# Twenty-four-matmul blocks turned into sixteen-matmul blocks in two places of a two-part transformer kernel

### What is the reference?

```python
def hybrid_layer(x, ...):
    h = rms_norm(x, norm_g)
    proj = jnp.einsum('btd,de->bte', h, w_in)
    q, k, v, gate_a, u_b, gate_b, q_idx, k_idx, w_idx, merge = jnp.split(proj, ...)
    ...
    attn = indexer_sparse_attention(q, k, v, q_idx, k_idx, w_idx, k_top)
    y_a = jnp.einsum('bte,ed->btd', attn * silu(gate_a), w_a)
    ...
    g_a, g_b = jnp.split(jax.nn.sigmoid(merge), 2, axis=-1)
    return x + jnp.einsum('btd,de->bte', g_a * y_a + g_b * y_b, w_out)
```

```python
def short_conv_branch(b_gate, c_gate, v, conv_w, w_out):
    return (b_gate * causal_dwconv(c_gate * v, conv_w)) @ w_out
...
merged = jax.nn.sigmoid(g_a) * y_a + jax.nn.sigmoid(g_b) * y_b
```

### What does the change do?

The last eight merge blocks of the second layer and all eight blocks of the mixer's first output product become wide. The two halves are multiplied by one VectorE operation over 512 columns and added by a second one. For the merge gates the sum goes to the SBUF tile `K.mg`, ScalarE's tanh reads it there, and the bank is free after the sum and no longer after the tanh.

```diff
+    def scaled_sum(e, K, kind, b, dst):
+        l, o = K.l, main.at(kind, K.l, b)[:, 0:2 * S].rearrange("p (a s) -> p a s", a=2)
+        e.wait_ge(*product.of(kind, l, b))
+        e.wait_ge(*row_ready(K.N))
+        e.tensor_tensor(o, o, K.N.row[:, META:T].unsqueeze(1).broadcast_to([128, 2, S]), ALU.mult).then_inc(
+            *v_step.done("both", kind, l, b))
+        e.wait_ge(*v_step.of("both", kind, l, b))
+        e.tensor_reduce(dst, main.at(kind, l, b)[:, 0:2 * S].rearrange("p (a s) -> p s a", a=2), AX, ALU.add).then_inc(
+            *v_out.done(kind, l, b))
+
+    def merge_wide(K, b):
+        return K.l > 0 and b < 8
...
-    def tanh_of(e, K, kind, b, dst):
+    def tanh_of(e, K, kind, b, dst, src=None):
         e.wait_ge(*v_out.of(kind, K.l, b))
-        e.activation(dst, bank_of(K, kind, b), ACT.Tanh, scale=0.5).then_inc(*s_step.done(kind, K.l, b))
+        e.activation(dst, bank_of(K, kind, b) if src is None else src, ACT.Tanh, scale=0.5).then_inc(*s_step.done(kind, K.l, b))
...
         for b in (*range(8, 16), *range(8)):
-            block(e, ("mg", l, b), "w_in", l, 2760 + 128 * b, K.x_q, K.nq, by=s_step)
+            block(e, ("mg", l, b), "w_in", l, 2760 + 128 * b, K.x_q, K.nq, by=v_out if merge_wide(K, b) else s_step,
+                  wide=merge_wide(K, b))
             tick(side)
...
-            scaled(e, K, "mg", b)
+            if merge_wide(K, b):
+                if b == 0:
+                    e.wait_ge(*piece.of("ix", l, 1, 7))
+                scaled_sum(e, K, "mg", b, K.mg[:, b, K.q0:T])
+            else:
+                scaled(e, K, "mg", b)
...
-            block(e, ("oa", b), "w_oa", 0, 128 * b, srca, S)
+            block(e, ("oa", b), "w_oa", 0, 128 * b, srca, S, wide=True, lead=(b == 0))
             tick(side)
...
-            e.scalar_tensor_tensor(x, x, 1.0, main.at("oa", b)[:, 0:S], ALU.add, ALU.mult).then_inc(*v_out.done("oa", b))
+            o = main.at("oa", b)[:, 0:2 * S]
+            y = o.rearrange("p (a s) -> p a s", a=2)
+            e.scalar_tensor_tensor(y, x.unsqueeze(1).broadcast_to([128, 2, S]), 1.0, y, ALU.add, ALU.mult).then_inc(
+                *v_step.done("both", "oa", b))
+            e.wait_ge(*v_step.of("both", "oa", b))
+            e.tensor_reduce(x, o.rearrange("p (a s) -> p s a", a=2), AX, ALU.add).then_inc(*v_out.done("oa", b))
```

More of the change, by code:

```diff
@@ L1526, in layer_scalar @@
                 e.wait_ge(*piece.of("ix", l, 1, 7))
-            tanh_of(e, K, "mg", b, K.mg[:, b, K.q0:T])
+            tanh_of(e, K, "mg", b, K.mg[:, b, K.q0:T], K.mg[:, b, K.q0:T] if merge_wide(K, b) else None)
             tick(side)
```

### What did one profiled run look like?

The page is one execution under the profiler, slowest core; times in us unless marked ns, Lnnn a source line. Parts: engine busy times, 40 slices in busy tenths (PEclk is TensorE's granted clock), DMA queues, the critical chain, the costliest instruction groups (busy, mean ns, idle before and its releaser), DMA issues.

```text
span 1212.9 us, 22031 instructions
## 1 busy us (share of the span) xinstructions
PE 1203.6 (99%) x8521; PEld 1116.2 (92%) x8521; DVE 623.2 (51%) x1415; ACT 739.8 (61%) x1395; POOL 976.9 (81%) x772
## 2 busy tenths in 40 slices
PE   9999999999999999999999999999999999999998
PEld 8999999999998888889999999998889988888886
DVE  6585555765645444312944678752555235444411
ACT  6556756566757666545646888874357347666642
POOL 4775678876679999898789667789899749898795
PEclk9999999999999999999999999999999999999999
DMA  7443445444445555555466555555556535655552
GB/s 253 168 157 125 155 140 187 161 159 137 150 155 200 191 190 187 179 191 191 157 204 213 181 170 183 185 172 191 173 193 225 172 106 175 208 190 181 186 191 104
DMA packets 60057, 213.38 MB, mean 176 GB/s; under 512 B 6672, under 2 KB 6960, under 8 KB 59824
## 3 DMA queue, kind: packets, MB, share of 16 engines
q1 hardware_dynamic: 57600, 207.74, 50.9%
q10 hardware_dynamic: 2352, 4.23, 1.4%
HBM read 210.86 MB, written 1.08 MB: 175 GB/s over the span
## 4 chain that ended last, share of the span: by engine, by line
PE 97%; DVE 1%; DMA 1%; ACT 0%; issue 0%; SPq 0%; DVEq 0%
PE bank L395 23%; PE bank L366 16%; PE bank L368 16%; PE bank L367 16%; PE bank L398 12%; PE bank L1610 2%; PE bank L1609 2%; PE bank L1611 2%; PE bank L955 1%; PE bank L1047 1%; PE bank L2063 1%; PE bank L2426 1%; PE bank L2428 1%; PE bank L2427 1%; PE bank L2478 1%; PE bank L2456 1%
## 5 line engine op out<-in xcount | busy, mean ns | idle before, releaser
L325 POOL TENSOR_TENSOR wlo<-raw,whi 128x512 fp32r<-128x512 f32 x768 | 976.7, 1304 | 223.1 <-ACT whi L317 222.2
L317 ACT ACTIVATE whi<-raw 128x1024 fp32r<-128x1024 f32 x387 | 405.1, 1053 | 55.5 <-DMA raw<-w_dram 26.1
L366 PE MATMUL bank<-xx,whi 128*128 128x256 f32 (+1 forms) x1216 | 352.0, 289 | 0.0
L368 PE MATMUL bank<-xx,wlo 128*128 128x256 f32 (+1 forms) x1216 | 343.4, 282 | 0.0
L367 PE MATMUL bank<-xx,whi 128*128 128x256 f32 (+1 forms) x1216 | 343.4, 282 | 0.0
L366 PEld LDWEIGHTS bank<-xx,whi 128*128 128x128 f32 x1216 | 228.7, 188 | 2.8 <-issue 1.5
L367 PEld LDWEIGHTS bank<-xx,whi 128*128 128x128 f32 x1216 | 229.2, 188 | 1.3 <-issue 1.0
L368 PEld LDWEIGHTS bank<-xx,wlo 128*128 128x128 f32 x1216 | 228.6, 188 | 0.0
L395 PE MATMUL bank<-xx,whi 128*128 128x512 f32 x768 | 193.3, 393 | 0.0
L395 PEld LDWEIGHTS bank<-xx,whi 128*128 128x128 f32 x768 | 137.5, 188 | 24.7
L366 PE MATMUL bank<-yy,whi 128*128 128x256 f32 (+1 forms) x390 | 113.3, 291 | 0.0
(11 more groups left out here) (317 smaller groups left out, 1601.3 us busy)
## 6 DMA issues: line engine op xcount, KB each, us to landing
raw<-w_dram SPq DMA_DIRECT2D x387, 512.0 KB, 3.2
ar<-sums_dram ACTq DMA_DIRECT2D x16, 256.0 KB, 4.0
h<-x_dram SPq DMA_DIRECT2D x4, 272.0 KB, 5.9
ar<-mem_dram SPq DMA_DIRECT2D x1, 1024.0 KB, 7.0
out_dram<-ar SPq DMA_DIRECT2D x4, 256.0 KB, 2.2
cst<-con_dram SPq DMA_DIRECT2D x1, 789.0 KB, 7.8
ar<-fin_dram SPq DMA_DIRECT2D x1, 512.0 KB, 5.8
cst<-con_dram SPq DMA_DIRECT2D x1, 134.0 KB, 7.3
```

The source lines that it names most:

```text
L317: e.activation(whi[:, i % NSPL, :], raw[:, i % NRAW, :], ACT.Copy).then_inc(*whi_done.done(i))
L325: return e.tensor_tensor(wlo[:, q, c0:c1], raw[:, i % NRAW, c0:c1], whi[:, q, c0:c1].bitcast(F), ALU.subtract)
L366: e.matmul(o, wh, both[:, 0, :], start=(i == 0), stop=False)
L368: m = e.matmul(o, wl, both[:, 0, :], start=False, stop=(i == len(feed) - 1))
```

### How fast was the old version?

| what | value |
| --- | --- |
| median of three runs | 1215.28 us (1215.26 to 1217.26) |
| profiled execution, its own time / its span | 1214.78 / 1212.9 us |
| TensorE busy | 1203.6 us, 99% |
| VectorE / ScalarE / GpSimd busy | 623.2 / 739.8 / 976.9 us |
| TensorE's share of the chain that ended last | 97% |
| granted TensorE clock | 0.999 of full |
| last eight merge blocks of layer two, and the side steps among them | 302.6 to 335.6 us |
| first output product of the mixer | 800.5 to 824 us |
| VectorE busy in 306.7 to 338.6 / 804 to 824 | 17.52 of 31.90 / 11.91 of 20.00 us |

### What did the forecast say?

The prediction took TensorE to bound the kernel in both places. A loss of 3.3 us less a gain of 0.8 us made 2.5 us more, 1217.8 us, between 1215.0 and 1219.3 us.

### Faster or slower?

The kernel needs nearly the same time, 0.30% more.

The changed kernel took 1219.01 us (median of 8 runs, 1218.19 to 1219.91), the kernel before 1215.27 us (median of 8, 1214.67 to 1217.26) on the same chip. The ratio is 1.0030, with a 95% interval of 1.0022 to 1.0039: slower by 3.74 us. The profiled execution of after has a span of 1216.5 us and itself took 1218.33 us.

A forecast was written before the change was run, and what follows sets the result against it.

The forecast's parts named there:

- The gain: On TensorE, each wide block was to take about 0.05 us less, 0.8 us for all sixteen.
- The price on VectorE: Two operations of about 0.69 us replace one of 0.42 us: about 1.0 us more a merge block, hidden in the mixer.
- The wait: In the second layer, VectorE's added-up delay was to make TensorE stand at the attention's transposes for about 3 us.
- ScalarE's chain: In the two steps after the delayed transposes, this chain was to stay tight and cost perhaps 0.3 us more.
- a reason given for the range: Strongest opposing way: VectorE's pauses or cheaper wide operations keep the delay from the transposes; only the gain remains, 1214.5 us.

### Why was the prediction right, and which term it missed?

The forecast was slower, 1217.8 us within 1215.0 to 1219.3; it is slower, 1219.01 us.

**The main cause.** The wide merge blocks give VectorE about 1.0 us more each, and VectorE was already the head of a chain without slack: VectorE's maxima of the attention scores, ScalarE's exponential and scaled copies, TensorE's transposes of them. The transposes began at 323.09 us before, while the second of the copies they read (322.81 to 323.30 us) was still running. The delay of three blocks adds up to about 3 us and lands on TensorE, which is the bottleneck; TensorE then waited 2.68 us at these transposes, where it had waited for nothing. With narrow blocks and only useless VectorE work of 1.13 us a block the kernel took 1219.85 us beside 1214.88 us before; with the mixer's part alone 1214.45 us. So VectorE's time is enough for the whole loss, nothing of it is left for the matmuls to explain, and the mixer has no part in it.

**The gain was right in kind, and even smaller.** Sixteen blocks at 0.05 us were to give 0.8 us. In the mixer the trace shows about 0.3 us for eight. Among the merge blocks with a side step after each, almost nothing came: between two side steps at 306 and 319 us, with three wide blocks between them, 0.04 us in all. A wide tile has one weight load and one matmul less, but the columns are the same: 512 and 256 against three times 256. TensorE's timeline of after in the mixer shows it, eight matmuls of 512 columns in 1.87 us, eight of 256 in 0.94 us:

```profile
813.52 2.02 PE L395 MATMUL bank<-yy,whi 128*128 128x512 f32 x8
815.39 1.10 PE L398 MATMUL bank<-yy,wlo 128*128 128x256 f32 x8
816.33 2.02 PE L395 MATMUL bank<-yy,whi 128*128 128x512 f32 x8
```

That is 0.351 us a tile; the narrow form took 2.86 us for eight, 0.357 us. The Trainium skill (TensorE: Matmul & The Clock Gate, Back-to-back issue gap) gives N / 2.4 + 2.5 ns for the distance of two matmuls at full clock, which it calls the isolated gap. By it an estimate would be 325 ns against 328 ns a tile. The trace agrees that there is next to nothing to gain, but its own distances are 8 to 9% longer. For a stream of weight loads and matmuls the same section has less, 131 ns at 512 columns; the trace has 234 ns.

**The price on VectorE was right.** Each of the two operations was put at 0.69 us; they took 0.69 to 0.70 us.

**The wait was right.** The forecast let the delay add up to some 3 us over the second, third and fourth block and reach the transposes in full. Between the attention's products on either side of them 3.07 us were lost. With one wide block alone, ahead of the same transposes, 1.00 us was lost, and with only the four blocks that VectorE works on behind that point 0.40 us.

**The forecast that ScalarE's chain would cost perhaps 0.3 us more in the next two steps did not come true in the changed kernel, for a reason that it had not seen.** With eleven useless matmuls put into TensorE's wait, that loss was there, 0.42 us. In the changed kernel TensorE came later to that point than ScalarE, being slow.

**The term that was missing: the clock.** The forecast's sum let TensorE go on at its old pace after the wait. It stood 2.7 us, and soon afterwards its granted clock fell from 1.00 to 0.50, which is 1.2 GHz instead of 2.4 GHz, for about 3.4 us. The merge block in that stretch took eight matmuls of 512 columns in 3.54 us where they take 1.87 us at full clock, and the stretch between the side steps lost 1.56 us. With the useless matmuls in the wait the clock stayed at 1.00, and the same block took 3.83 us where it took 3.84 us in the kernel before. Of the two levels the Trainium skill says the same (TensorE: Matmul & The Clock Gate, What's actually happening): the clock has an idle state at 1.2 GHz and a busy one at 2.4 GHz; the stretches of this trace agree, with 0.50 and 1.00 wherever they hold no change of level. Set against the 0.42 us that it hides, the clock is worth 1.13 us in the merge stage of the profiled executions; in the medians the useless matmuls brought 0.56 to 0.95 us.

The trace's sum is 3.07 + 1.56 us lost, less 0.08 us in the other merge blocks and 0.26 us in the mixer: 4.3 us, where the forecast had 2.5 us. The missing clock is 1.56 us of that difference and the gain put too high 0.5 us; the 0.3 us for the next two steps, which did not come, work the other way. The medians differ by 3.74 us only. In the profiled pair 0.6 us of the 4.3 us are made up by the lead that after had before its first wide block, in code that is the same; between all kernels here that code scattered from 0.62 us earlier to 0.98 us later than in the kernel before. So the 1.2 us by which the forecast's total was too low is not the size of one term. The measured 1219.01 us lies 0.3 us below the upper end of the range, and that it does is partly luck, since the clock's term was in neither the sum nor a reason given for the range.

### What carries over to other kernels?

When TensorE is full, a change that lightens it by joining matmuls of the same number of columns is worth a few nanoseconds a tile (here about 5), and the work that it hands to another engine has to be checked against the tightest chain through that engine, not against its busy share: VectorE was 55% busy in this stretch before the change, and of four added microseconds ahead of the transposes three still came through in full; only the first fell into idle time. Look for the places where TensorE begins an operation in the very moment in which its operand is done; there is no idle time to warn of them, and delays of all the in-order steps ahead of them add up there. A wait of a few microseconds on TensorE is to be priced with the slow clock behind it.

### What did the runs show of the hardware?

TensorE's clock reacted to waits of under 3 us. After 2.7 us of standing (the full change) it fell to half about 1.4 us after work had begun again and stayed there for about 3.4 us; after 2.67 us (the merge blocks alone wide) it fell at the end of the wait, for about 3.4 us; after 2.96 us (narrow blocks with the VectorE work alone) it fell 1.0 us before the end of the wait, for about 6.8 us; and after 0.60 us and a shorter stop (one wide block) it did not fall. The block behind the wait lost 1.56, 1.14 and 2.27 us in the first three. So nearly the same wait is followed by different losses, and what decides that wasn't measured.

It also differs between executions of one kernel. With the VectorE work alone, four executions took 1218.77, 1219.55, 1220.14 and 1220.33 us with mean granted clocks of 0.999, 0.998, 0.997 and 0.996. The eight of the changed kernel had 0.997 or 0.998, the eight with the useless matmuls in the wait 0.999 or 1.000. These are means over a whole execution, and only the profiled ones show where the clock was low.
